# Sample attention: first scores ahead of the output products, and TensorE's program as a loop

### What does this kernel compute?

```python
def one(args):                      # one sequence of the sample group
    ql, qr, cn, krn, pages = args
    c_past = pool_c[pages].reshape(-1, KV_LORA)       # 4096 x 256
    kr_past = pool_kr[pages].reshape(-1, QK_ROPE)     # 4096 x 64
    s_past = einsum('thl,kl->htk', ql, c_past) + einsum('thr,kr->htk', qr, kr_past)
    s_new = einsum('thl,sl->hts', ql, cn) + einsum('thr,sr->hts', qr, krn)
    ...
    p = softmax(concatenate([s_past, s_new], axis=-1), axis=-1)
    return (einsum('htk,kl->thl', p[..., :n_past], c_past)
            + einsum('hts,sl->thl', p[..., n_past:], cn))
```

### Which lines change?

In `pe_sample` the first scores of sequence b are issued ahead of the output products of sequence b - 1. The Python loop that wrote TensorE's program out for sequences 1 to 6 becomes a hardware loop of three passes, so that `b` and `half` in the semaphore waits are values computed from the loop's register. The first and the last sequence stay outside the loop.

```diff
                 turn(b, j, 4, first, half)
+                scores(b, j, 0, first)
                 if not first:
                     values(b - 1, 1 - j)
-                scores(b, j, 0, first)
                 turn(b, j, 5, first, half)
                 turn(b, j, 6, first, half)
                 head(b, j, first)
...
             pe.sem_inc(spt_done, 1)
             pe_sample(0, 0, 0, first=True)
-            for i in range(0, NB // 2 - 1):
+            with pe.Fori(0, NB // 2 - 1) as i:
                 pe_sample(2 * i + 1, 1, i)
                 pe_sample(2 * i + 2, 0, i + 1)
             pe_sample(NB - 1, 1, NB // 2 - 1)
```

### Where does the old version spend its time?

One profiled execution on the slowest core, in us unless ns is written; L12 is line 12 of the kernel. 1 busy time (PEld: TensorE's weight loads), 2 busy tenths in 40 slices (PEclk: granted clock), 3 DMA queues, 4 the chain that ended last, 5 costly groups with the idle time before them and its releaser, 6 DMA issues.

```text
span 2070.4 us, 33717 instructions
## 1 busy us (share of the span) xinstructions
PE 2014.6 (97%) x13380; PEld 1911.4 (92%) x13380; DVE 1267.7 (61%) x1750; ACT 664.3 (32%) x1111; POOL 564.9 (27%) x284
## 2 busy tenths in 40 slices
PE   9999999998999999988999999999999999999998
PEld 8999999998988999865659999999999999999996
DVE  2999999946647787744334326754545454544547
ACT  4222222225235555543342114422222222222222
POOL 4722443301201010134211155312122222222224
PEclk9999999999999999999999999999999999999999
DMA  6422233215420000266534432111111111111103
GB/s 216 152 93 72 83 111 98 79 53 194 131 74 23 16 22 7 62 242 239 217 118 151 135 96 82 37 46 52 41 51 41 51 41 52 41 52 41 52 31 129
DMA packets 157661, 182.45 MB, mean 88 GB/s; under 512 B 13517, under 2 KB 130527, under 8 KB 153421
## 3 DMA queue, kind: packets, MB, share of 16 engines
q1 hardware_dynamic: 139744, 107.90, 17.2%
q0 software_dynamic: 8320, 46.27, 5.8%
q10 hardware_dynamic: 9469, 26.36, 3.4%
HBM read 149.43 MB, written 31.93 MB: 88 GB/s over the span
## 4 chain that ended last, share of the span: by engine, by line
PE 88%; DVE 6%; issue 2%; ACT 2%; DMA 1%; POOL 0%; ACTq 0%; another core or an unknown queue 0%; SPq 0%; DVEq 0%
PE psa L2189 27%; PE psb L2189 27%; PE psa L2849 6%; PE psb L2849 6%; PE psa L2382 4%; PE psb L2382 4%; PE pst L2461 1%; PE psb L2650 1%; PE pst L2629 1%; PE psa L2597 1%; PE psb L2597 1%; DVE pbuf L1758 1%; PE psb L2335 1%; PE pst L2632 1%; PE psa L2198 1%
## 5 line engine op out<-in xcount | busy, mean ns | idle before, releaser
L1472 POOL TENSOR_TENSOR wlo<-wraw,whi 128x1024 fp32r<-128x1024 f32 x64 | 172.6, 2711 | 561.4 <-ACT whi L1264 561.4
L1574 DVE SCALAR_TENSOR_TENSOR pst<-g_ext,wtap,pst 128x512 f32<-128x512 f32 x464 | 306.9, 748 | 0.0
L1342 POOL TENSOR_TENSOR wlo<-wraw,whi 128x1024 fp32r<-128x1024 f32 x64 | 154.6, 2422 | 388.3 <-ACT whi L756 293.4
L2079 DVE TENSOR_SCALAR hg<-ueg,fwv,vec 128x1024 f32<-128x1024 f32 x22 | 20.7, 942 | 229.6 <-ACT ueg L1298 225.3
L2189 PE MATMUL psa<-x1h,whi 128*128 128x352 f32 x504 | 109.2, 325 | 0.0
L2189 PE MATMUL psb<-x1h,whi 128*128 128x352 f32 x504 | 109.1, 325 | 0.0
L2189 PE MATMUL psa<-x1h,wlo 128*128 128x352 f32 x504 | 108.7, 323 | 0.0
L2189 PE MATMUL psb<-x1h,wlo 128*128 128x352 f32 x504 | 108.7, 323 | 0.0
L2189 PE MATMUL psa<-x1l,whi 128*128 128x352 f32 x504 | 108.6, 324 | 0.0
L2189 PE MATMUL psb<-x1l,whi 128*128 128x352 f32 x504 | 108.6, 324 | 0.0
L2082 DVE SCALAR_TENSOR_TENSOR hg<-ueg,fwv,hg 128x1024 f32<-128x1024 f32 x44 | 97.0, 2204 | 5.7 <-DVE hg L2079 0.2
(11 more groups left out here) (550 smaller groups left out, 5260.9 us busy)
## 6 DMA issues: line engine op xcount, KB each, us to landing
wraw<-in_w_up SPq DMA_DIRECT2D x44, 512.0 KB, 3.8
wraw<-in_w_in SPq DMA_DIRECT2D x37, 512.0 KB, 3.8
wraw<-in_w_down SPq DMA_DIRECT2D x22, 512.0 KB, 3.3
xt_d<-tmp POOLq DMA_DIRECT2D x8, 528.0 KB, 3.5
gb_d<-stg ACTq DMA_DIRECT2D x8, 528.0 KB, 2.6
ga_d<-stg ACTq DMA_DIRECT2D x8, 528.0 KB, 4.1
ma_d<-stg ACTq DMA_DIRECT2D x8, 528.0 KB, 2.9
tmp<-gb_d SPq DMA_DIRECT2D x8, 528.0 KB, 3.7
```

The lines of the kernel that those rows point to most:

```text
L1342: nc.gpsimd.tensor_tensor(wlo[:, n % HL, :], wraw[:, n % RAW, :], whi[:, n % HL, :].bitcast(F32), ALU.subtract).then_inc(lo_done, 1)
L1472: nc.gpsimd.tensor_tensor(wlo[:, (ns + 2) % HL, :], wraw[:, (ns + 2) % RAW, :], whi[:, (ns + 2) % HL, :].bitcast(F32), ALU.subtract).then_ ...
L1574: half[x] = link(nc.vector.scalar_tensor_tensor(out=dst, in0=src, scalar=tap(k_), in1=pst[:, x, :], op0=ALU.mult, op1=ALU.add))
```

### How long did it take before?

| quantity | value |
|---|---|
| median of 3 runs | 2056.47 us (2054.08 to 2057.42) |
| profiled execution, its own time | 2072.19 us |
| its span in the trace | 2070.4 us |
| PE busy | 2014.6 us (97%) |
| DVE busy | 1267.7 us (61%) |
| ACT busy | 664.3 us (32%) |
| POOL busy | 564.9 us (27%) |
| stretch 962 to 985 us (one sequence): PE, DVE, ACT busy | 20.98, 9.04, 8.02 us of 23 |

### What was predicted before the run?

The prediction took TensorE as the limit: the move zero, register operations 3 us and jumps 6.9 us, together +10 us, less some 3 us absorbed by waits, so +7 us: 2063 us, range 2053 to 2074.

### Faster or slower?

The kernel needs nearly the same time, 0.15% more.

| kernel | median (us) | ratio to before, 95% interval |
|---|---|---|
| before | 2055.45 (20 runs, 2053.67 to 2059.17) | |
| after | 2059.26 (20 runs, 2055.56 to 2062.05) | 1.0015, 1.0009 to 1.0021 |

The kernel became slower by 0.15%: 3.1 us by the ratio (1.8 to 4.3 us by its interval), 3.8 us by the medians. The profiled execution of after took 2060.14 us, its span is 2058.3 us. The profiled execution of before was 12 us longer than that, although before is the faster kernel, so the two cannot be subtracted; experiment 1 takes a second trace of before.

The account below looks back on a forecast made before the run.

Parts of the forecast that it names:

- the prediction's own classes: Whole kernel's time against before: faster 0.19, within 0.2% 0.26, slower 0.55.
- The move is worth nothing: TensorE's steady stage: scores and output products change places, no wait removed, slack for the later gather; counted as zero.
- Two jumps back at 3.45 us each: TensorE's loop: each of two jumps stalls for instructions not at hand, priced from VectorE's query copy; 6.9 us.
- About 36 register operations a sequence: TensorE's loop waits: 55 ns each, 11.9 us over six sequences without overlap, a quarter charged, 3 us.
- Some 3 us are taken up by waits within the stage: Steady stage: existing waits absorb some 3 us of the +10 us added cost, leaving +7 us.
- The way to the other side: TensorE mid-turn: body stays at hand, gaps of 0.87 and 0.44 us vanish, 1.3 us in six sequences, giving 2049 us.

Follow-up runs that it names:

- experiment 1: The kernel before, unchanged, traced a second time: median 2055.59 us, ratio to before 0.9999 (0.9990 to 1.0007).

### Why was the prediction right on the side and wrong in its steps?

The forecast was 2063 us, slower, in a range of 2053 to 2074 us; measured were 2059.26 us, slower by 3.1 us (1.8 to 4.3 us). The side and the range held, but the prediction's own classes say less: a change of 0.15% lies within 0.2%, which it gave a chance of 0.26, and it gave 0.55 to a greater loss. The steps mostly did not hold: the loss has another cause than the one that was priced, the range held because it was 21 us wide, and the sum came within 4 us by luck: a term of 6.9 us that is not there was partly set off by a gain of 3 us that no run shows.

**The main cause** is that the two halves of the change meet at one wait. With the first scores ahead, the output products start later, so the cache buffer that they read is freed later, and the gather that refills it lands later, just when the first turn of the next sequence is due. The loop then puts register operations between that landing and the turn. In the written-out program before (its second trace, of an execution of 2054.84 us), the turn came 8.19 us after the gather was issued (984.07 to 992.26), and gathers landed after 5.4 to 5.8 us: some 2.5 us of slack. After the change the turn is due 5.47 us after the issue (989.63 to 994.17 + 0.93 = 995.10), the gather lands after 5.7, and the turn starts after 6.05. Over its six sequences the turn starts 0.59 us late in the mean: about 0.28 us of it because the gather lands after the due time, 0.31 us by the register operations behind its wait. The issue in that trace of before, then the issue and the landings of the same sequence's gathers in after (the fastest is the first gather's):
```profile
984.07 0.94 POOL L1434 DMA_INDIRECT cb<-in_cache_kv_latent,idx  x1 [9.94 <-PE psb L2650]
```
```profile
989.63 0.94 POOL L1434 DMA_INDIRECT cb<-in_cache_kv_latent,idx  x1 [12.04 <-PE psb L2650]
```
```profile
DMA to landing us min/median/max: 5.7/7.6/8.8
```
One steady sequence took 20.82 us before and 21.47 us after. With the move alone it took 20.82, with the loop alone 20.98. With the loop and the move, but half of the products back in front, so that the buffer is freed in time, it took 20.84; with the loop and the move, but the wait for the gather placed behind the others, 21.08, and the whole kernel 1.0000 times the time before (0.9991 to 1.0009), against 1.0015 (1.0009 to 1.0021) for the change as it is.

**The sum over the stage**, trace against trace: 146.26 us from the first probability transposes to the last before, 149.01 after, +2.75 us, which is inside the measured 1.8 to 4.3. The four steady sequences bring 4 x 0.65 = 2.6 and the fifth, the last in the loop, 0.4 (20.65 to 21.06). The last step of the stage brings 0.7 (19.76 to 20.46), with the move alone too: ScalarE's last copies come behind its conversions of the values, which wait for the output products. Against that the first period is 1.0 shorter (22.56 to 21.60), since a slow copy of VectorE is missing (below). By the same measure the loop alone adds 0.72 us to the stage and the move alone takes 0.86 us off it; made together they add 2.75 us. The timed runs by themselves would not show this: they give the loop alone 2.3 us (0.6 to 4.1) and the move alone 0.2 us (-1.6 to 2.1).

Step by step:

- *The move is worth nothing, since the trace shows slack for the later gather.* This step failed. The scores take about 2.7 us and the slack was about 2.5 us. By itself the move just fitted (the gather set the turn back by 0.12 us in the mean, and the new order of scores and products saved 0.13 us), and with the loop it did not. The slack was said to be there and was never worked out, though the rows for it (issue, landing, the turn that needs it) were in the trace.
- *Two jumps back at 3.45 us each, 6.9 us.* Wrong by all of it. The branch took 76 to 231 ns, and with the loop alone a period with a jump in it was 20.97 us against 20.98 without. The price came from a copy of VectorE that took 3.63 us once; that it was a stall for instructions was a guess. The instruction queue moved 99 packets after and 106 before, so the body stayed at hand after the first pass. The Trainium skill, on the page "Runtime: NRT & Kernel Launch", section "Instruction fetch mechanics", says that a taken branch stalls for a fetch if its target is not in the current window of 2 pages, and that TensorE holds 2048 instructions, in blocks of 256. The trace agrees with the 2048, and not with a window of two such blocks: the loop's body has about 900 products and weight loads, showed no stall at its jumps and was not fetched again.
- *About 36 register operations a sequence, at 55 ns and a quarter of them in the open, 3 us.* The size came out near by luck; the place was wrong. They take 32 to 65 ns on TensorE and cost nothing where the engine is busy: in the loop alone, with two waits exchanged, the period is 20.82 us with all of them still there. They cost where they stand behind the wait that ends last: 0.16 us a sequence ahead of the probability transposes with the loop alone, all of it gone when the two waits there are exchanged, and about 0.3 us between a gather's landing and its turn. That makes an estimate of 0.5 us a sequence, 3 us over six; but the larger part is there only because the move had used up the gather's slack, and with the loop alone the stage grew by 0.7 us.
- *Some 3 us are taken up by waits within the stage.* No run shows that. What did come back was 1.0 us at the first period, and 0.13 us a sequence at the joint of scores and products: with the scores in front the two together take 6.72 us (984.81 to 991.53), in the other order 6.85 us (981.84 to 988.69).
- *The way to the other side: gaps of 1.3 us in mid-turn vanish with the loop.* They were not there to be won: a second trace of the kernel before, at a span of 2053.0 us, has none of them. That the body stays at hand after the first pass, the other half of this way, came true.

### What carries over to other kernels?

Before an order of work is changed on the engine that sets the time, work out the slack of every transfer whose buffer it frees: issue to need, less issue to landing, here 8.19 less about 5.7 us; a delay of that size is free alone and costs as soon as anything else is added. In a hardware loop put the wait that ends last behind all others, because the register operation for a later wait is only done when the earlier wait is over (0.18 us less at one such place, 0.29 us at another). And compare the profiled execution's own time with the timed runs before its rows are priced: here it was 16 us off, and the gaps were its own.

### What did the runs show that had not been expected?

The register operations of a wait run in the order of the program, behind the waits in front of them. At one place in after, ScalarE's copy ended at 1003.06 + 0.58 = 1003.64 us, the register operation for VectorE's copy ran then (1003.7), though VectorE had been done since 1002.99, and the transposes began at 1003.88. The Trainium skill, on the page "Advanced Engine Details and Errata", section "Control Flow Timing", gives about 108 ns for a compare-and-branch; on TensorE it took 76, 213 and 231 ns here, and the measurement decides.

A copy of VectorE (L1838) of 0.18 us took 4.23 to 4.39 us once, in the first pass of VectorE's loop, in the second trace of before, with the loop alone (with its two waits exchanged too) and with half of the products put back, but at most 0.21 us in the three traces with all of the products behind the scores. In the second trace of before:
```profile
928.86 4.25 DVE L1838 COPY qc<-qall 128x64 f32 x1
```
The first period is 22.56 to 22.73 us long in those traces, against 20.89 us with the move alone. Why it goes away with the move was not tried.
